# The pool's mixing weight multiplied into its branch weight once, in place of a product per tile

### What is the reference?

```python
def _multiscale_pool(u, w_pool, pool_scale):
    ...
    diff = (pooled - uf.reshape(B, S, N_POOL_GROUPS, POOL_GC)).astype(u.dtype)
    mixed = jnp.einsum('bsgc,gcd->bsgd', diff, w_pool)
    return mixed.reshape(B, S, POOL_WIDTH) * pool_scale

h = _rmsnorm(x, g_mix_pre)
u_pool, q, k, v, gates = split(h @ w_in + b_in)
y_pool = _multiscale_pool(u_pool, w_pool, pool_scale)
y_attn = _sliding_window_sink_attention(rotary(q), rotary(k), v, sinks)
g_pool, g_attn = sigmoid(gates)
merged = g_pool * (y_pool @ w_branch_pool) + g_attn * (y_attn @ w_branch_attn)
x = x + _rmsnorm(merged @ w_out, g_mix_post)
h2 = _rmsnorm(x, g_mlp_pre)
x = x + _rmsnorm(square(relu(h2 @ w_up)) @ w_down, g_mlp_post)
```

### Which lines change?

`w_pool`, its scale and `w_branch_pool` are multiplied once. `w_pool` is now handed over transposed, loaded as float32 by SyncE's queue among the small constants (before: by GpSimd's queue, cast to bf16), and multiplied by the scale on VectorE. In slot t = 0 each round multiplies it on TensorE with that round's part of the branch weight, and ScalarE writes the product over that part. The branches then read the differences, of which there are two buffers now; `pool_mix` is gone from TensorE and ScalarE.

```diff
         const(bug[:], b_ug, "c_small", "bug")
         const(pscale[:], pool_scale, "c_small", "pscale")
+        const(wpoolf, w_pool, "c_small", "wpool")
         const(sink8[:], attn_sinks.partition_broadcast(128), "c_small")
...
             if t == LAST:
                 sp.wait_ge(*ge("pv_mm", LAST, 7))
-                sp.wait_ge(*ge("pool_mm", LAST, 3))
+                sp.wait_ge(*ge("diff", LAST, 3))
+                sp.wait_ge(*ge("ba_mm", LAST - 1, 7))
...
-        def pool_mix(a, gi):
-            take(4 + gi % 2, "yp", a, gi)
-            pe.wait_ge(*ge("diff", a, gi))
-            if a == 0 and gi == 0:
-                pe.wait_ge(*ge("w_pool"))
-            pe.matmul(bank[4 + gi % 2], lhsT=wpool[:, gi, :], rhs=diffT[:, gi, :], start=True, stop=True).then_inc(*inc("pool_mm", a, gi))
+        def fuse(fo):
+
+            take(0, "fused", fo)
+            if fo == 0:
+                pe.wait_ge(*ge("c_dve", "wpool"))
+            for g in range(4):
+                m = pe.matmul(bank[0][:, g * 128:(g + 1) * 128], lhsT=wpool[:, g, :],
+                              rhs=wmix[:, fo, 2048 + g * 128:2048 + (g + 1) * 128], start=True, stop=True)
+            m.then_inc(*inc("fuse_mm", fo))
...
             if fo == 0 and i == 0:
-                pe.wait_ge(*ge("yp", t, 3))
+                pe.wait_ge(*ge("diff", t, 3))
+            if t == 0 and i == 0:
+                pe.wait_ge(*ge("fused", fo))
...
-                rhs = ypool[:, c, :] if i == 0 else yattn[:, t % 2, c, :]
+                rhs = diffs[t % 2][:, c, :] if i == 0 else yattn[:, t % 2, c, :]
...
                     gate(t, fo, 0)
+                    if t == 0:
+                        fuse(fo)
...
                 prob_transposes(a, 7)
-                pool_mix(a, 0)
-                pool_mix(a, 1)
...
                     values(a, 7)
-                    pool_mix(a, 2)
-                    pool_mix(a, 3)
...
-        def pool_mix(a, gi):
-            sc.wait_ge(*ge("pool_mm", a, gi))
-            if a > 0 and gi == 0:
-                sc.wait_ge(*ge("bp_mm", a - 1, 7))
-            sc.activation(out=ypool[:, gi, :], in_=bank[4 + gi % 2], func=AF.Identity,
-                          scale=pscale[:, gi:gi + 1]).then_inc(*inc("yp", a, gi))
+        def fuse(fo):
+            sc.wait_ge(*ge("fuse_mm", fo))
+            sc.copy(out=wmix[:, fo, 2048:2560], in_=bank[0]).then_inc(*inc("fused", fo))
...
                     gate(t, fo, 0)
+                if t == 0:
+                    fuse(fo)
                 if a < NT:
                     exps(a, fo)
...
-            if a > 0:
-                ve.wait_ge(*ge("pool_mm", a - 1, gi))
+            diffT = diffs[a % 2]
+            if a > 1:
+                ve.wait_ge(*ge("bp_mm", a - 2, 7))
...
         ve.wait_ge(*ge("c_small", ""))
+        same("c_dve", "wpool", as_=after(ve.tensor_tensor(out=wpool[:], in0=wpoolf, in1=pscale[:].unsqueeze(2).broadcast_to([128, 4, 128]),
+                                                          op=ALU.mult)))
         after(ve.tensor_scalar(out=nsink8[:], in0=sink8[:], scalar1=-1.0, scalar2=None, op0=ALU.mult))
...
-        po.dma_start(out=wpool[:], in_=w_pool).then_inc(*inc("w_pool", by=16))
...
-            if a < NT:
+            if a < LAST:
                 halo(a)
...
-        "w_pool": f(f(w_pool)[0].transpose(1, 0, 2)),
+        "w_pool": f(f(w_pool)[0].transpose(2, 0, 1)),
```

More of the change, by code:

```diff
@@ L27 @@
 ENGINE_EVENTS = (
-    "qkv_mm", "u_mm", "gp_mm", "ga_mm", "bp_mm", "ba_mm", "s_mm", "pt_mm", "pv_mm", "qk_tr", "pool_mm", "wo_mm", "up_mm", "dn_mm", "h_tr",
-    "presq", "hTc", "u", "qkev", "gp", "ga", "ex", "es", "yat", "yp", "postsq", "x1sq", "relu", "ffsq", "c_act",
+    "qkv_mm", "u_mm", "gp_mm", "ga_mm", "bp_mm", "ba_mm", "s_mm", "pt_mm", "pv_mm", "qk_tr", "fuse_mm", "wo_mm", "up_mm", "dn_mm", "h_tr",
+    "presq", "hTc", "u", "qkev", "gp", "ga", "ex", "es", "yat", "fused", "postsq", "x1sq", "relu", "ffsq", "c_act",
     "h", "qkvp", "cp", "mx", "nm", "nms", "ptm", "den", "rec", "t12", "mixn", "x1", "h2", "diff", "win_d", "act", "ffn", "c_dve",
@@ L121, in build_once @@
     ptmp = sb("ptmp", [128, 2, 528], F32)
-    diffT = sb("diffT", [128, 4, 512], BF16)
+    diff_even = sb("diff_even", [128, 4, 512], BF16)
     qT = sb("qT", [128, 4, 4, 128], BF16)
@@ L139, in build_once @@
     yattn = sb("yattn", [128, 2, 4, 512], BF16)
-    ypool = sb("ypool", [128, 4, 512], BF16)
+    diff_odd = sb("diff_odd", [128, 4, 512], BF16)
     zone_x = place[0]
@@ L209, in build_once @@
     tmpn = gt[:].rearrange("p a b n -> p a (b n)")
+    diffs = (diff_even, diff_odd)
+    wpoolf = gt[:, 0, 0, :].rearrange("p (g c) -> p g c", g=4)
     for name in ENGINE_EVENTS:
         ev.sem[name] = es.enter_context(nc.semaphore(name))
-    dma_events = ["c_gpre", "c_qkv", "c_small", "c_gains", "w_qkv", "w_u", "w_out", "w_pool", "gpost2"]
+    dma_events = ["c_gpre", "c_qkv", "c_small", "c_gains", "w_qkv", "w_u", "w_out", "gpost2"]
     dma_events += ["w_mix%d" % f for f in range(8)] + ["cast%d" % c for c in range(16)] + ["wl%d" % c for c in range(16)]
```

### What does the profiler show before the change?

How to read it: one execution, slowest core, us unless ns; L and a number is a source line. 1 busy time by engine, 2 the same in 40 slices (tenths; PEclk the granted TensorE clock), 3 DMA queues, 4 the chain that set the end, 5 groups by cost and what they waited for, 6 DMA issues and landing times.

```text
span 1781.6 us, 25596 instructions; the slowest of 8 cores (1773.5 to 1781.6 us)
## 1 busy us (share of the span) xinstructions
PE 1588.4 (89%) x7773; PEld 729.1 (41%) x7928; DVE 761.1 (43%) x1238; ACT 572.8 (32%) x1420; POOL 543.2 (30%) x673
## 2 busy tenths in 40 slices
PE   1547998889888989897799999999999999999997
PEld 1223443434343434443344444444444444444443
DVE  2264767575857675663341321413214132141320
ACT  2144454545444554442231221312213022130220
POOL 2253665665546564542201102011020110201102
PEclk9757999999999999998999999999999999999999
DMA  9923768686755150416650201112011120111101
GB/s 176 194 74 89 95 176 121 166 130 144 142 108 153 31 160 11 143 73 218 201 160 36 83 1 71 48 38 81 1 72 48 48 71 1 72 47 48 48 1 60
DMA packets 102469, 162.13 MB, mean 91 GB/s; under 512 B 63808, under 2 KB 63936, under 8 KB 101440
## 3 DMA queue, kind: packets, MB, share of 16 engines
q1 hardware_dynamic: 99840, 132.55, 24.7%
q0 software_dynamic: 2496, 27.92, 11.3%
HBM read 125.45 MB, written 65.01 MB: 107 GB/s over the span
## 4 chain that ended last, share of the span: by engine, by line
PE 69%; DVE 11%; issue 6%; ACT 5%; DMA 4%; POOL 4%; DVEq 0%; SPq 0%; ACTq 0%; POOLq 0%
PE ps L597 12%; PE pb L611 6%; PE pa L611 6%; PE pt L597 6%; PE pv L597 6%; PE pa L610 6%; PE pb L610 6%; PE pb L509 5%; ACT prob L658 3%; PE pb L422 3%; DMA sink<-attn_sinks 3%; PE ps L451 2%; PE pa L522 2%; DVE gt L845 2%; PE pa L536 2%
## 5 line engine op out<-in xcount | busy, mean ns | idle before, releaser
L995 POOL TENSOR_SCALAR stats<-stats 128x1 f32<-128x1 f32 x128 | 34.7, 271 | 859.2 <-ACT tmp L767 726.5
L973 DVE TENSOR_TENSOR act<-rl 128x512 bf16<-128x512 f32 x256 | 190.5, 748 | 231.8 <-ACT rl L759 230.9
L509 PE MATMUL pb<-hT,wmix 128*128 128x512 bf16 x985 | 247.0, 392 | 12.7 <-DVE gt L853 9.0
L597 PE MATMUL ps<-h2T,wup 128*128 128x512 bf16 x1003 | 231.5, 381 | 10.2 <-ACT rl L759 9.1
L611 PE MATMUL pb<-wdn,act 128*128 128x512 bf16 x512 | 194.0, 379 | 1.1
L611 PE MATMUL pa<-wdn,act 128*128 128x512 bf16 x512 | 194.0, 379 | 1.1
L610 PE MATMUL pa<-wdn,act 128*128 128x512 bf16 x492 | 186.5, 379 | 0.0
L610 PE MATMUL pb<-wdn,act 128*128 128x512 bf16 x491 | 186.1, 379 | 0.0
L597 PEld LDWEIGHTS ps<-h2T,wup 128*128 128x128 bf16 x1024 | 100.5, 98 | 131.4 <-issue 11.8
L509 PEld LDWEIGHTS pb<-hT,wmix 128*128 128x128 bf16 x1024 | 95.5, 100 | 122.2 <-issue 33.0
L650 ACT ACTIVATE gt<-pb,bug 128x512 f32<-128x512 f32 x128 | 88.6, 692 | 125.9 <-PE pb L509 122.2
(11 more groups left out here) (149 smaller groups left out, 2265.4 us busy)
## 6 DMA issues: line engine op xcount, KB each, us to landing
xres<-x SPq DMA_DIRECT2D x36, 512.0 KB, 4.6
x_d<-xres SPq DMA_DIRECT2D x32, 512.0 KB, 5.6
xb<-x_d SPq DMA_DIRECT2D x32, 512.0 KB, 3.3
y<-xb SPq DMA_DIRECT2D x32, 512.0 KB, 2.6
xin<-x SPq DMA_DIRECT2D x28, 512.0 KB, 5.1
s_wup<-w_up POOLq DMA_DIRECT2D x8, 1024.0 KB, 16.0
h_d<-h2b SPq DMA_DIRECT2D x32, 256.0 KB, 3.1
s_wdn<-w_down POOLq DMA_DIRECT2D x8, 1024.0 KB, 15.5
```

The lines of the kernel that those rows point to most:

```text
L509: m = pe.matmul(bank[2 + i], lhsT=wmix[:, fo, c0:c0 + 128], rhs=hT[:, t % 3, k, :], start=k == 0, stop=k == 7)
L597: m = pe.matmul(bank[4 + j % 4], lhsT=wup[:, j, k, :], rhs=h2T[:, t % 2, k, :], start=k == 0, stop=k == 7)
L973: ve.tensor_tensor(out=act[:, j, :], in0=r, in1=r, op=ALU.mult).then_inc(*inc("act", t, j))
```

### How fast was the old version?

| what | value |
|---|---|
| time, median of 3 runs | 1784.63 us (1783.85 to 1785.48) |
| the profiled execution: its own time; span of its slowest core | 1782.68 us; 1781.6 us |
| busy in the span: TensorE, VectorE, ScalarE, GpSimd | 89%, 43%, 32%, 30% |
| chain that ended last: TensorE, VectorE, issue, ScalarE, DMA, GpSimd | 69%, 11%, 6%, 5%, 4%, 4% |
| start to the first slot's rounds with gates (t = 0) | about 165 us |
| one slot of the mixer (t = 1 to 5) | about 94 us |
| the MLP | from 893 us to the end |

### What happened to the run time?

About level: a run takes 0.33% less time than it did.

The changed kernel takes 1777.81 us (median of 5 runs, 1777.14 to 1778.79), the kernel before 1783.85 us (5 runs beside it): a ratio of 0.9967, 95% interval 0.9956 to 0.9978, so 6.0 us less. The profiled execution's slowest core has a span of 1776.8 us, 4.8 us less than before. The times given further down are medians over the executions in which the cores of both dies kept about the same clock.

What follows compares the result with a forecast made beforehand. TensorE was taken to bound the mixer, busy 89% of the span. From 1784.6 us, minus 14.6 for products and evictions, plus 2 for fusion and 5.7 for the start: 1777.7, predicted as 1778 us, range 1771 to 1785.

Steps and rivals of the forecast that it cites:

- the products and the evictions cost TensorE 2.1 us per slot: Mixer, slot's end: without pool products and evictions two TensorE stretches fall away, 0.49 + 1.6 = 2.1 us per slot.
- the fusion, the multiplication of the two weights in the eight rounds of slot 0, costs 2 us: Slot 0: eight fusions of four 128-column matmuls cost TensorE 0.3 us each; ScalarE's copies fit its idling, save first round.
- the load delays the start by 5 us, with the multiplication 5.7 us, unabsorbed: Start: float32 weight load ahead of the last small constant, 5 us, plus 0.7 us VectorE multiplication; 5.7 us later, unabsorbed.
- the forecast 12.6: Mixer: six slots with a next tile, at 2.1 us saved each, give 12.6 us of the 14.6 us gain.
- the forecast 1.5: Slot ahead of the six slots with a next tile: about 1.5 us saved, part of the 14.6 us gain.
- The prediction's way to a slower kernel, 1792 us: Load 10 us, fusions 3, VectorE's and GpSimd's chains return all but 6 us of gain; chance of slower 0.09.

### Why was the prediction right, and why two of its terms were not?

The prediction was 1778 us, and 1777.8 us were measured. The kernel gets faster by 6.0 us (0.9967, interval 0.9956 to 0.9978) because taking the pool's four products per tile and ScalarE's evictions of them off TensorE's path saves about 2 us in each slot of the mixer (the step for one tile of 512 tokens), 13.0 us from ScalarE's first gate of slot 0 to that of slot 7. Against that, loading `w_pool` as float32 among the small start constants makes the kernel start its first projections 11.8 us later. With the load moved back into GpSimd's queue, and its multiplication by the scale to the end of the slot ahead of slot 0, the kernel took 1763.8 us against 1782.55 us before (0.989, interval 0.988 to 0.991): without the late start the change gains 18.7 us. With the new load and its cast alone, and everything else as before, it took 1792.4 us, 9.9 us more than before.

- That the products and the evictions cost TensorE 2.1 us per slot: right. At the end of slot 4, from which the prediction read it, the two stretches around the products shrank by 2.10 us, and slots 1 to 5 take 93.1 us each in place of 95.1 us. VectorE's and GpSimd's chains behind the slots do not take it back. With the products put back without evictions, 8.9 of the 13.0 us return (the kernel took 1787.3 us, with the late start in it); so the products themselves are the larger part, the wait for ScalarE's evictions the smaller.
- That the fusion, the multiplication of the two weights in the eight rounds of slot 0, costs 2 us: mis-sized; it costs nothing measurable. TensorE does spend the time, 0.23 us per round, but in that slot it waits for the attention's exponentials anyway. With the fusion left out, the slot takes 86.8 us, with it 86.6 us. The failed step is that time on TensorE was added to the sum as if TensorE bounded that slot too; without the fusion the attention scores of a round wait 0.3 to 0.5 us, and these waits took it up.
- That the load delays the start by 5 us, with the multiplication 5.7 us, unabsorbed: unabsorbed was right, the size was half of it (11.8 us; 9.9 to 11.0 us in three other kernels with the same load). The estimate took one more load of 128 rows to cost little more than the 4.2 us of the scale's 128 tiny rows. `w_pool` itself landed 6.1 us behind the scale, and the multiplication took 0.8 us; these two terms were nearly right. What was missed is the last constant, `sink`, which follows it: it landed 4.7 us behind `w_pool`, where it had landed 1.5 us behind the scale before. The old load of `w_pool` had run in the other queue at that very time, in 1 KB packets, and the two queues moved equal numbers of packets, so the last constant passed quickly beside it. With the load moved behind all the constants, out of the way of `sink`, that wait is still 4.8 us, and the kernel takes 1769.0 us; with the load in the other queue it is 1.1 us, and 1763.8 us. A further 1.7 us, by which the scale lands later in the changed kernel's trace, was not isolated; most of it is missing in the three other kernels.
- That the sum came out within 0.2 us is luck, since two errors cancel: the start costs 6 us more than forecast, and the rest gains 18.7 us in place of the forecast 12.6. Of these 6 us, 2 are the fusion, and 1.1 are slot -1, the one ahead of slot 0, which gained 2.6 us in the kernel with the load in its old queue in place of the forecast 1.5. Most of the remainder lies in slots 3 and 4, which gained 3.6 and 2.8 us there. TensorE stood at the lower of its two clock levels (granted clock 0.5) in these two slots for 13.2 us before and for 4.7 us in that kernel (mean of the cores), which goes with a larger gain; that it is the cause was not tested.
- The prediction's way to a slower kernel, 1792 us, was a load of 10 us, a fusion of 3 us and most of the slots' gain given back by VectorE's and GpSimd's chains. The load did cost about that; the fusion cost nothing, and the gain was not given back.

### What carries over to other kernels?

An operation that is moved into the set-up is not free there: ask which wait ends last at the start, and what the new load is queued ahead of. A load that nothing needs for 100 us belongs behind those that something waits for (1769.0 us here in place of 1777.8), or in the other queue (1763.8 us). And work on the busiest engine is to be priced by the stage it lands in: TensorE's products lengthened slots 1 to 5, but in slot 0 it had time to spare for the fusion.

### What did the runs show of the hardware that was not expected?

Two busy DMA queues moved equal numbers of packets, whatever the size: 147 and 147 in 6 us, 167 and 167 in 4.5 us, 124 and 124 in 4 us; over all traces, in 493 of 504 stretches of 4 us at the start, the counts agree within a tenth. The time of a small load thus depended on the packets in the other queue: 128 rows of 32 bytes landed 4.7 to 4.8 us behind the load ahead of them beside packets of 6 KB, and 1.1 to 1.5 us beside packets of 1 KB. Their own size counted for much less: 128 rows of 2 KB landed 6.1 us behind the load ahead of them, beside packets of 6 KB. The number of rows was not varied. Taking a load out of one queue can so make another queue slower: with the load of `w_pool` gone from GpSimd's queue, and not yet under way in SyncE's, the first projection came 3.6 us later (55.9 us against 52.3 us).
